# Even layer's queries made turned by their products, and more homes for bias tiles in the first two layers

## The diff under test

The even layer's 512 latent and 512 local query columns become two products of the turned kind, with the local scale of 1/8 applied as they are copied out; the blocks of `w_in` are cut at 1024, 1224, 1736 instead of 1024, 1536, 512. Heads are paired with their neighbours, so that two heads of one local unit share one key head, whose turned keys are written to both halves of the partitions. VectorE's reordering copies and the transposes of the queries go. The uk products go to the rings `d` and `s`. In the layers of the first block, two more homes for bias tiles lie in the second half of `N`, open once `N` is turned, and the first two preparations (grouped queries and keys) move from unit 4 to unit 2.

```diff
-        preps.append(dict(src="O", pieces=[512, 640], d=P, dst=("N", 0), scale=HD ** -0.5))
-        preps.append(dict(src="proj", pieces=[GQ_K], d=P, dst=("N", 512), scale=1.0))
+        preps.append(dict(src="O", pieces=[512, 640], d=P, dst=("N", 0), scale=HD ** -0.5, at=2))
+        preps.append(dict(src="proj", pieces=[GQ_K], d=P, dst=("N", 512), scale=1.0, at=2))
...
-    stage("linear", lhs="hT", k=KD, blocks=columns(w_in, 1536, first=512), dst="proj", loose=True,
-          turn=("X", before), lead=2)
+    stage("linear", lhs="hT", k=KD, blocks=columns(w_in, 1024, first=512) + columns(w_in, EV_Q, first=1024), dst="proj",
+          loose=True, turn=("X", before), lead=2)
...
-    stage("linear", lhs="hT", k=KD, blocks=columns(w_in, 512) + columns(w_in, EV_W, first=1536), dst="proj", loose=True)
+    latents, windowed = [], []
+    for asked, c0, c1, scale in ((latents, 0, 512, 1.0), (windowed, EV_Q, EV_Q + 512, HD ** -0.5)):
+        stage("linear", lhs="hT", k=KD, blocks=columns(w_in, c1, first=c0), dst="proj", loose=True,
+              parts=[across(0, c0, scale), across(256, c0 + 256, scale)])
+        asked.extend([(len(stages) - 1, 0), (len(stages) - 1, 1)])
+    stage("linear", lhs="hT", k=KD, blocks=columns(w_in, EV_W, first=EV_Q + 512), dst="proj", loose=True)
...
-    where = (("mid", 2048), ("DOf", 512))
-    for p in range(2):
-        preps.append(dict(src="O", pieces=[P * (2 * p + m) for m in range(2)], d=P, dst=where[p],
-                          scale=HD ** -0.5, after=[("vector", staged)]))
-        if p == 0:
-            preps.append(dict(src="proj", pieces=[1736], d=P, dst=("DOf", 256), scale=1.0))
+    units, groups = [], []
     for p in range(4):
-        name, col = where[p // 2]
-        units.append(dict(needs=[2 * (p // 2), 1], group=p // 2, dv=HD, causal=True, jobs=[
-            dict(q=(name, HD * m, HD, col + 256 * (p % 2)), k=("DOf", HD * m, HD, 256), v=("proj", 1864 + HD * m),
-                 slot=2 * m + p % 2, bias=bias("band", p + 4 * m + 8), sink=p + 4 * m) for m in range(2)]))
+        units.append(dict(needs=[], flips=windowed, group=p // 2, dv=HD, causal=True, jobs=[
+            dict(q=("proj", HD * m, HD, EV_Q + 256 * (p // 2) + IN_W * (p % 2)), k=("DOf", HD * m, HD, 256 + 256 * (p // 2)),
+                 v=("proj", 1864 + HD * (p // 2)), slot=2 * (p % 2) + m, bias=bias("band", 2 * p + m + 8), sink=2 * p + m)
+            for m in range(2)]))
...
-        bias_home, bias_after, lodger = [], [], {}
-        for m in range(len(biases)):
-            around = [(even[0] + n) % BIAS_SLOTS for n in range(BIAS_SLOTS)] + [BIAS_SLOTS, BIAS_SLOTS + 1] if even else []
-            home = around[(m - even[0]) % len(around)] if m in even else m % BIAS_SLOTS
-            bias_home.append(home)
+        bias_home, bias_after, lodger, made_by = [m % BIAS_SLOTS for m in range(len(biases))], [], {}, {}
+        for n, (kind, args) in enumerate(stages):
+            asked = sorted({j["bias"] for u in args.get("units", []) for j in u["jobs"] if j["bias"] is not None})
+            if any(j.get("selected") for u in args.get("units", []) for j in u["jobs"]):
+                more = [BIAS_SLOTS, BIAS_SLOTS + 1]
+            elif "diff" in args:
+                more = [BIAS_SLOTS + 2, BIAS_SLOTS + 3]
+            else:
+                continue
+            around = [(asked[0] + i) % BIAS_SLOTS for i in range(BIAS_SLOTS)] + more
+            for i, m in enumerate(asked):
+                bias_home[m], made_by[m] = around[i % len(around)], args.get("turned")
...
-                        if bias_after[m] is not None:
+                        if bias_home[m] >= BIAS_SLOTS + T:
+                            pool.wait_ge(*lane.of(("hT", made_by[m], T - 1, 4)))
+                        elif bias_after[m] is not None:
                             pool.wait_ge(*lane.of(("bias_used", bias_after[m])))
                         elif bias_home[m] >= BIAS_SLOTS:
-                            pool.wait_ge(*lane.of(("latent_turned", 1)))
+                            pool.wait_ge(*lane.of(("used", uk_block)))
...
+                pe.wait_ge(*lane.of(("lin", s["src"], 0, 1)))
+                small_turn([proj[:, t, 1736:1864] for t in range(T)], P)
                 pe.wait_ge(*lane.of(("latent_normed",)))
                 small_turn([proj[:, t, 512:640] for t in range(T)], P)
-                pe.wait_ge(*lane.of(("lin", s["src"], 0, 1)))
-                for r in range(2):
-                    small_turn([proj[:, t, P * p:P * p + P] for p in (2 * r, 2 * r + 1) for t in range(T)], P)
...
-                    banks = [bank(lane, "a") for _ in range(2)]
+                for r, ring in enumerate("ds"):
+                    banks = [bank(lane, ring) for _ in range(2)]
...
-                elif kind == "latent_heads":
-                    for i in range(2):
-                        dve.wait_ge(*lane.of(("lin", s["src"], i, 1)))
-                    for t in range(T):
-                        do(dve.tensor_copy(O[:, t, 0:512].rearrange("p (q m c) -> p m q c", q=4, m=2),
-                                           proj[:, t, 1224:1736].rearrange("p (m q c) -> p m q c", q=4, m=2)))
```

More of the change, by code:

```diff
@@ L41 @@
 OD_W = 1840
+EV_Q = 1224
 D_FF = 2816
@@ L251, in plan @@
               turn=("N", before), lead=2)
-        projected = len(stages) - 1
+        projected = turned_in = len(stages) - 1
         if l == 0:
@@ L305, in plan @@
         groups.append(dict(slots=4, dv=HD, out=[(0, 4, "O", 768)]))
-        stage("attend", preps=preps, units=units, sets=groups, loose=True, diff=l,
+        stage("attend", preps=preps, units=units, sets=groups, loose=True, diff=l, turned=turned_in,
               turn_at={7: (0, 1, 0)})
@@ L360, in plan @@
     uv = block(a["ev_w_uv_2"][0].rearrange("h c d -> c h d"), P, 8, HD)
-    stage("latent_heads", uk=uk, uv=uv, src=projected, loose=True)
+    stage("latent_heads", uk=uk, uv=uv, src=projected, flips=latents, loose=True)
     staged = len(stages) - 1
-    preps, units, groups = [], [], []
-    where = (("mid", 2048), ("DOf", 512))
-    for p in range(2):
-        preps.append(dict(src="O", pieces=[P * (2 * p + m) for m in range(2)], d=P, dst=where[p],
-                          scale=HD ** -0.5, after=[("vector", staged)]))
-        if p == 0:
-            preps.append(dict(src="proj", pieces=[1736], d=P, dst=("DOf", 256), scale=1.0))
+    units, groups = [], []
     for p in range(4):
-        name, col = where[p // 2]
-        units.append(dict(needs=[2 * (p // 2), 1], group=p // 2, dv=HD, causal=True, jobs=[
-            dict(q=(name, HD * m, HD, col + 256 * (p % 2)), k=("DOf", HD * m, HD, 256), v=("proj", 1864 + HD * m),
-                 slot=2 * m + p % 2, bias=bias("band", p + 4 * m + 8), sink=p + 4 * m) for m in range(2)]))
+        units.append(dict(needs=[], flips=windowed, group=p // 2, dv=HD, causal=True, jobs=[
+            dict(q=("proj", HD * m, HD, EV_Q + 256 * (p // 2) + IN_W * (p % 2)), k=("DOf", HD * m, HD, 256 + 256 * (p // 2)),
+                 v=("proj", 1864 + HD * (p // 2)), slot=2 * (p % 2) + m, bias=bias("band", 2 * p + m + 8), sink=2 * p + m)
+            for m in range(2)]))
     for g in range(2):
-        groups.append(dict(slots=4, dv=HD, out=[(2 * m, 2, "O", 512 + 256 * m + P * g) for m in range(2)]))
+        groups.append(dict(slots=4, dv=HD, out=[(0, 4, "O", 512 + 256 * g)]))
     for p in range(4):
@@ L382, in plan @@
         groups.append(dict(slots=4, dv=HD, out=[(0, 4, "O", 256 * g)]))
-    stage("attend", preps=preps, units=units, sets=groups, turn_at={9: (4, 5, 1), 10: (6, 7, 1)}, loose=True,
-          after=[("scalar", staged)])
+    stage("attend", preps=[], units=units, sets=groups, turn_at={9: (4, 5, 0), 10: (6, 7, 1)}, loose=True)
     attended = even_attended = len(stages) - 1
@@ L479, in plan @@
                 first = min(n for n, u in enumerate(units) if m in u["needs"])
-                args["prep_at"].setdefault(max(first - 2, -1), []).append(m)
+                args["prep_at"].setdefault(args["preps"][m].get("at", max(first - 2, -1)), []).append(m)
     return stages, blocks, biases, vectors
@@ L519, in build @@
         slot_landed = [sem(f"slot_landed{n}") for n in range(SLOTS)]
-        bias_landed = [sem(f"bias_landed{n}") for n in range(BIAS_SLOTS + T)]
+        bias_landed = [sem(f"bias_landed{n}") for n in range(BIAS_SLOTS + 2 * T)]
         vec_landed = [sem(f"vec_landed{n}") for n in range(VEC_SLOTS)]
@@ L620, in build @@
                  "latT2": NF[:, 512:768].rearrange("p (k s) -> p k s", k=1)}
-        flats = {"N": NF, "hT": hT[:, :, :].rearrange("p k s -> p (k s)"), "mid": mid[:, :], "DOf": DOf, "proj": flat}
-        even = sorted({j["bias"] for _, s in stages for u in s.get("units", []) for j in u["jobs"]
-                       if any(x.get("selected") for v in s["units"] for x in v["jobs"])})
-        bias_home, bias_after, lodger = [], [], {}
-        for m in range(len(biases)):
```

(52 more changed lines are left out.)

## What the kernel has to compute

```python
def even_mixer(x, w_in, ckv_gain, w_uk, w_uv, sinks, w_out, rel_table):
    B, S, _ = x.shape
    q_a, c_kv, q_i, k_i, w_i, q_b, k_b, v_b = split_cols(x @ w_in, EVEN_WIDTHS)
    o_a = dsa_attention(q_a, c_kv, q_i, k_i, w_i, ckv_gain, w_uk, w_uv, rel_table[:, :A_HEADS])
    o_b = banded_attention(q_b.reshape(B, S, B_HEADS, HEAD_DIM),
                           k_b.reshape(B, S, B_KV_HEADS, HEAD_DIM),
                           v_b.reshape(B, S, B_KV_HEADS, HEAD_DIM),
                           rel_table[:, A_HEADS:A_HEADS + B_HEADS], B_WINDOW, sinks)
    o = jnp.concatenate([o_a.reshape(B, S, -1), o_b.reshape(B, S, -1)], axis=-1)
    return o @ w_out
...
    q_lat = jnp.einsum('bshd,hdc->bshc', q_a.reshape(B, S, A_HEADS, HEAD_DIM), w_uk)
```

## Baseline

| | before |
|---|---|
| median of 3 runs | 2481.34 us (2480.24 to 2483.01) |
| profiled execution, its own time | 2480.83 us |
| profiled execution, span | 2479.0 us, 34219 instructions |
| granted TensorE clock, mean | 0.978 |
| TensorE matmul busy | 2400.6 us, 97% |
| VectorE / ScalarE busy | 482.4 us, 19% / 390.3 us, 16% |
| GpSimd busy | 110.7 us, 4% |
| DMA | 568.15 MB, mean 229 GB/s |
| chain that ended last | PE 94%, ACT 2%, DVE 2%, issue 1%, DMA 1% |

### Its profile

The page is one execution under the profiler, slowest core; times in us unless marked ns, Lnnn a source line. Parts: engine busy times, 40 slices in busy tenths (PEclk is TensorE's granted clock), DMA queues, the critical chain, the costliest instruction groups (busy, mean ns, idle before and its releaser), DMA issues.

```text
span 2479.0 us, 34219 instructions
## 1 busy us (share of the span) xinstructions
PE 2400.6 (97%) x15111; PEld 1365.1 (55%) x15111; DVE 482.4 (19%) x1210; ACT 390.3 (16%) x950; POOL 110.7 (4%) x190
## 2 busy tenths in 40 slices
PE   7999999999999999999999998999999999999997
PEld 4779675777766467776766674333333333333332
DVE  3231002332000352200023531011101110111012
ACT  1330000151000141200013421111111111111010
POOL 2210100001000020100001100000000000000000
PEclk9799999989999999999999998999999999999999
DMA  9548824514434273343425145999999999999993
GB/s 298 198 44 154 284 86 140 203 69 170 145 136 149 81 246 119 109 160 136 156 86 196 52 171 217 379 391 334 376 384 389 337 369 391 380 347 369 390 372 153
DMA packets 244535, 568.15 MB, mean 229 GB/s; under 512 B 10320, under 2 KB 21776, under 8 KB 244384
## 3 DMA queue, kind: packets, MB, share of 16 engines
q1 hardware_dynamic: 232352, 532.24, 58.7%
q0 software_dynamic: 12032, 33.67, 6.0%
HBM read 556.69 MB, written 9.18 MB: 228 GB/s over the span
## 4 chain that ended last, share of the span: by engine, by line
PE 94%; ACT 2%; DVE 2%; issue 1%; DMA 1%; DVEq 0%; SPq 0%; ACTq 0%
PE ps_d L1361 16%; PE ps_x L1388 8%; PE ps_s L1361 8%; PE ps_a L1152 8%; PE ps_d L1152 8%; PE ps_a L933 7%; PE ps_a L958 5%; PE ps_x L1169 5%; PE ps_s L1169 5%; PE ps_x L1394 4%; PE ps_x L1068 3%; PE ps_s L1001 3%; PE ps_x L1001 3%; PE ps_a L1050 2%; PE ps_a L1136 2%; PE ps_d L1136 2%
## 5 line engine op out<-in xcount | busy, mean ns | idle before, releaser
L1388 PE MATMUL ps_x<-slots,PT 128*32 128x512 f32 x1792 | 212.9, 592 | 0.8 <-ACT PT L1782 0.8
L1361 PE MATMUL ps_d<-slots,hT 128*32 128x512 f32 x1792 | 195.8, 593 | 0.6 <-ACT hT L1732 0.6
L1361 PE MATMUL ps_d<-slots,N 128*32 128x512 f32 x1792 | 196.0, 593 | 0.0
L1152 PE MATMUL ps_a<-hT,slots 128*128 128x256 f32 x864 | 191.0, 379 | 3.7 <-issue 3.7
L1152 PE MATMUL ps_d<-hT,slots 128*128 128x256 f32 x864 | 190.9, 379 | 0.0
L1152 PEld LDWEIGHTS ps_a<-hT,slots 128*128 128x128 f32 x864 | 163.8, 190 | 31.3 <-issue 9.8
L1152 PEld LDWEIGHTS ps_d<-hT,slots 128*128 128x128 f32 x864 | 164.2, 190 | 22.3
L933 PE MATMUL ps_a<-slots,hT 128*128 128x512 f32 (+4 forms) x352 | 134.6, 539 | 6.7 <-DMA slots<-in_w_in 3.5
L2485 DVE TENSOR_TENSOR proj<-proj,ps_d 128x512 f32<-128x512 f32 x33 | 22.7, 688 | 594.5 <-PE ps_d L1152 523.2
L1388 PEld LDWEIGHTS ps_x<-slots,PT 128*32 128x32 f32 x1792 | 58.2, 110 | 132.9 <-issue 132.9
L1361 PEld LDWEIGHTS ps_d<-slots,hT 128*32 128x32 f32 x1792 | 56.4, 110 | 129.2 <-issue 128.4
(11 more groups left out here) (371 smaller groups left out, 2425.8 us busy)
## 6 DMA issues: line engine op xcount, KB each, us to landing
slots<-in_moe_w_gate SPq DMA_DIRECT2D x56, 2048.0 KB, 9.5
slots<-in_moe_w_up SPq DMA_DIRECT2D x56, 2048.0 KB, 10.6
slots<-in_moe_w_down SPq DMA_DIRECT2D x56, 2048.0 KB, 11.2
slots<-in_ffn_w_gate_up SPq DMA_DIRECT2D x20, 2048.0 KB, 10.0
slots<-in_ffn_w_down SPq DMA_DIRECT2D x10, 2048.0 KB, 9.0
slots<-in_w_in SPq DMA_DIRECT2D x8, 2048.0 KB, 9.7
slots<-in_ff_w_gate SPq DMA_DIRECT2D x5, 2048.0 KB, 8.2
slots<-in_ff_w_up SPq DMA_DIRECT2D x5, 2048.0 KB, 7.8
```

Source lines behind the costliest of these rows:

```text
L1152: last = pe.matmul(b[:, f * S:(f + 1) * S], v[:, k, (f0 + f) * P:(f0 + f + 1) * P], hT[:, k, :], start=(k == 0), stop=(k == KD - 1))
L1361: last = pe.matmul(b[TILE * j:TILE * j + TILE, :], x_of[i][:, k, TILE * c:TILE * c + TILE], views[w][:, k, :], start=(k == 0), stop=(k == ...
L1388: last = pe.matmul(b0[TILE * j:TILE * j + TILE, :], mine(f + o, c), v[:, f + o, 512 * half:512 * half + 512], start=(first and o == 0), st ...
```

## Expected

TensorE was taken to bound the kernel through its waits and its clock. Savings of 4.4 + 2 + 3 + 2 + 1 = 12.4 us took 2481.3 to about 2469 us, between 2460 and 2477.

## Timing with the edit

The kernel now needs 1.2% less time.

The changed kernel takes 2451.28 us (2450.75 to 2451.64, four runs) against 2481.8 us of the kernel before in the same session: ratio 0.9881, 95% interval 0.9867 to 0.9896, so 30 us faster. The profiled execution has a span of 2449.1 us (before 2479.0), TensorE busy 2374.7 us, mean granted clock 0.989 (before 0.978).

What follows compares the result with a forecast made beforehand.

Steps and rivals of the forecast that it cites:

- The even layer's ladder: Memory product to first local scores: transposes, copies and waits go, 5.0 us saved, 0.6 us allowed for new block, net 4.4.
- The even layer's clock: Even layer: the shorter ladder may spare a short slow stretch of TensorE too, about 1 us.
- The waits of the first two layers: Earlier alibi tile and filled wait save 2 us of idle time in layer 1; layer 0's bias wait costs nothing.
- The clock of the first two layers: Layer 1: perhaps 6 us from full clock at half a chance, 3 us; layer 0: part of slow stretch spared, 2 us.
- the filled wait: Layer 0: key/query transposes moved to unit 2 fill a TensorE wait and may spare part of the slow stretch, 2 us.
- The other side: Clock still falls after opening units, stays low in layer 1 and even layer: about 2487 us; slower was given 0.04.

## Review

### Why the prediction was wrong

Predicted were 2469 us, 12.4 us less; measured 2451.3 us, 30.5 us less. The direction held, and the even layer's total came out about right. The term of the clock in the first two layers was mis-sized by 15 us (5 us predicted, 20 us measured), which took the time out of the range; a wait that was put at nothing added 2 to 3 us.

**Main cause of the outcome.** In the first microseconds of the first two layers' attentions TensorE sits idle for less time, above all because a bias tile no longer lands late, and its clock is no longer halved there. The two attentions had taken 58.5 and 54.5 us at a mean granted clock of 0.74 and 0.84, about 30 and 17 us of them at 1.2 GHz; they take 43.8 us each, all at 2.4 GHz. With the kernel before left as it was, its wait of 4.3 us for the tile included, and 26 idle transposes a layer put into TensorE's two gaps, they took 46.4 and 46.2 us at clock 1.00, and the kernel went from 2480.1 to 2464.8 us. So of the 25.4 us that the two attentions gave, 20.4 us are the clock's, 4.5 us the wait's and 0.5 us the moved preparation's. That filling the gaps keeps the clock up is shown; that the late tile alone brought it down is not, as in the profile of the kernel before layer 0's clock had fallen at 103 us, ahead of the gap that this tile leaves on TensorE.

**The even layer's ladder, predicted 4.4 us net.** It was to shrink from 10.8 to 5.8 us, and 0.6 us were allowed for a block of 200 columns. It shrank to 5.12 us, as the uk products overlap in the pipeline, and the products' stages from the start of the index products to the end of the memory product took 80.0 us before (813.61 to 893.61) and 79.9 us after (789.55 to 869.48), so the 0.6 us are not seen. The ladder itself gave 5.6 us; with the even layer's part alone the kernel took 2476.1 us against 2480.1, ratio 0.9979, 5.2 us with an interval of 2.2 to 8.2. Right, a little low.

**The even layer's clock, predicted 1 us.** The slow stretch did go (0.89 to 1.00 over the local and latent units), but their 30.7 us stayed 30.7 us, so this term gave nothing. VectorE's waits for bias tiles grew from 2.4 to 4.4 us: the later tiles come through GpSimd's queue, and the units ahead of them are done sooner. The chain of waits of the changed kernel, in order of time (start us, us, what):

```profile
878.40 0.67 POOL bias_t L895 x2
879.07 0.39 issue
879.46 8.09 DMA bias_t<-line_scratch
887.55 0.02 issue
887.57 0.04 DVE bias_t L2144
```

TensorE is idle for 3.5 of those 30.7 us (1.75 us before), and this chain runs through a load and VectorE where that of the kernel before ran through TensorE. What the faster clock gave here, the loads took.

**The waits of the first two layers, predicted 2 us in layer 1 and none in layer 0.** Measured were 2.2 us in layer 1 and 2.3 us in layer 0: so much longer were the attentions of the kernel before with its gaps filled by idle transposes than those with the new homes alone (46.2 and 46.4 against 44.0 and 44.1 us), all at clock 1.00. The nothing for layer 0 is a second step that failed. In layer 0 the trace of before showed TensorE almost always busy, which was taken for "the wait costs nothing". It was busy because it ran at half speed: the wait was hidden under the slow clock, and with the clock at 2.4 GHz and the wait kept it came out. The change removed both.

**The clock of the first two layers, predicted 3 + 2 us.** This is the step that failed first of all. For layer 1 the slow stretch of 16.5 us at 0.51 was priced at 6 us with a chance of one half; it vanished in the changed kernel, and full clock gave 8.3 us. The Trainium skill, "TensorE: Matmul & The Clock Gate", section "Terms", puts the loss at the throttled time times what the clock lacks, here about half of 16.5 us, an estimate; the measured 8.3 us agree. For layer 0 there stood 2 us, though 37.4 us had run at 0.59; full clock gave 12.1 us with the late tile kept, and with the wait gone too the attention was 14.7 us shorter. The same rule, an estimate from that page of the Trainium skill, makes 15 us of those 37.4 us (times 0.41). The 14.7 us agree with it; the 12.1 us lie below it mostly by the wait of 2.3 us that comes out at full clock.

**The reason given for the clock.** The prediction let the preparation at unit 2 ("the filled wait") spare part of layer 0's slow stretch. With that preparation put back at unit 4 alone the kernel took 2450.9 us, no different from the changed one's 2451.3 us, at clock 1.00 and with the gap of 1.38 us open again. With the bias homes put back alone it took 2458.8 us, and from 2455.3 to 2469.9 us. With the even layer's part in all of them, the kernel took 2476.1 us without either, 2458.8 us with the preparation alone and 2450.9 us with the homes alone. So the homes bring the whole gain by themselves, and the preparation, which also shortens TensorE's idle time, would bring 17 of the 25 us without them, though not in every execution.

**The other side.** In the profile of the changed kernel the clock fell after the opening units in neither layer nor in the even one; the way to 2487 us did not come up.

**What stays open.** What exactly tips the clock isn't settled. With the preparation early and the old homes, TensorE's gaps in layer 1 before the fall were 0.57, 0.15, 0.50 and 0.15 us, and the clock fell in the profiled execution; with the new homes and the preparation late they were 1.38 and 0.16 us, and it held. Their sums, 1.4 and 1.5 us, do not tell the two apart, and by their mean clocks two of the four executions of the first kind held as well. Of six attentions that open with gaps of 1.38 and 0.16 us, in three traces, the clock fell right behind these in one, layer 0 of the kernel before, and held past them in five. No run filled only one of the two gaps of the kernel before.

### What to carry to other kernels

Where a stage shows TensorE "busy" at a granted clock under 1, read its busy time at full clock before calling a wait ahead of it free: the slow stretch is a loss besides the waits and hides them, here 20 of 25 us against 4.5 us for the late tile's wait itself. A load that lands a few microseconds late at the head of a stretch of small matmuls deserves a home of its own; where it can't have one, idle transposes in TensorE's gaps took 20 of those 25 us out of the attentions and 15 us out of the whole kernel. And when a part of a stage becomes faster, look at which loads are asked for only inside it, since these come next.

### What the runs showed of the hardware that was not expected

- The clock fell without any long gap. In the layers of the first block, between matmuls of 0.1 to 0.3 us each, gaps of 1.38, 0.16 and 2.10 us, with TensorE busy in between, were followed by about 17 us at 1.2 GHz, although TensorE was busy all through those (16.50 of 16.50 us in layer 1 of the kernel before). In layer 0 of the same execution the low clock lasted some 30 us, behind gaps of 1.38 and 0.16 us. The Trainium skill, "TensorE: Matmul & The Clock Gate", section "A second HAM failure mode: psum-queue depth-cycling", tells of short idle times between groups of matmuls in a bf16 kernel that make the clock go up and down; this trace agrees in so far as a fall followed the short gaps above, but it shows one fall in each attention.
- The same code did not lose its clock at the same moment: 103 us in one execution (58.5 us for the stage), 109 us in another (54.5 us), in a layer that starts within 1.1 us of the same time. The kernel before spread over 7.2 us in 13 executions, with mean clocks from 0.976 to 0.982, the longest time at the lowest clock; the changed one's four lay within 0.9 us, and four with the preparation at unit 4 over 8.0 us, at 0.987 to 0.990.
- A gap of 3.9 us in layer 0's feed-forward, 3.7 us and without a low clock behind it in the profile of the kernel before (32 matmuls in 7.14 us), was followed by a short low stretch in that of the changed one (8.83 us), which cost 1.9 us with the longer gap. Of the four other profiles three show the stretch, behind gaps of 3.6 to 3.9 us, and one doesn't, behind 3.3 us.
